# Three raw weight buffers from the first V pieces on, with the last block's tokens kept in DRAM

## The diff under test

The third raw buffer is used from the fourth V piece on (`P_RAW = P_ROUND`) and lies where the picks' transposed indices were. The last block's tokens `x_last`, which stood in that part of SBUF, are now computed into a place that the fourth row buffer also uses, stored to DRAM (512 KB) at once, and loaded from there into `held`, twice 512 KB, when the first block is finished. VectorE's copy of them into `held` is gone. The fourth gather waits for the store. The transposes of the last block come two slots later, and with them all its later steps.

```diff
-    X_TURNED_AT.append(ADDED_AT[-1] + 2)
+    X_TURNED_AT.append(ADDED_AT[-1] + 4)
...
-    wr.append(sb("wr2", [128, NPIECE, 128], F32, gl_at))
+    wr.append(sb("wr2", [128, NPIECE, 128], F32, rows_at))
...
-    x_last_at = (end - 4 * KD * C) // 64 * 64
-    assert gl_at + 4096 <= x_last_at
-    x_last = sb("x_last", [128, KD, C], F32, x_last_at)
+    x_last = sb("x_last", [128, KD, C], F32, gl_at - 4 * D + 2 * PC4)
...
-    P_RAW = 2 * HPV + STEADY
+    P_RAW = P_ROUND
...
         cover_store(3)
+        sp.wait_ge(S["alone_ready"], 7)
+        sp.dma_start(last_d, x_last[:, :, :]).then_inc(S["last_kept"], 16)
+
+        def x_last_load():
+
+            sp.wait_ge(S["last_kept"], 16)
+            sp.wait_ge(S["turned"], 2)
+            for c in range(2):
+                sp.dma_start(held[:, :].rearrange("p (k c t) -> p k c t", c=2, t=C)[:, :, c, :], last_d
+                             ).then_inc(S["last_kept"], 16)
+
         def load_ahead(slot_):
 
+            if slot_ == WIDE_AT[1] + 1:
+                x_last_load()
             p = 2 * HPV + slot_ + 4
             if p >= N_PIECES:
                 return
             q = raw_of(p)
-            if p == P_RAW + 2:
-                sp.wait_ge(S["m_lo"], KEPT)
             sp.wait_ge(S["lo_done"], p - 1 if p < P_RAW + 2 else p - 2)
...
             elif s == 3:
+                pool.wait_ge(S["last_kept"], 16)
                 for u in range(2):
                     pool.wait_ge(S[f"hid_kept{u}"], 16 * KEPT // 2)
...
-            else:
-                wait("alone_ready", 7)
-                wait("turned", 2)
-                dve.tensor_copy(held[:, :].rearrange("p (k c t) -> p k c t", c=2, t=C),
-                                x_last[:, :, :].unsqueeze(2).to_broadcast([128, KD, 2, C])
-                                ).then_inc(S["staged"], 1)
...
-                if b_ and slot_ == WIDE_AT[b_]:
-                    x_wide(b_)
...
                 if slot_ == TURNED_AT[b_]:
-                    pe.wait_ge(S["staged"], 2 * b_ + 2)
+                    pe.wait_ge(S["staged"], b_ + 2)
                     turned()
                 if b_ and slot_ == X_TURNED_AT[b_]:
-                    pe.wait_ge(S["staged"], 2 * b_ + 1)
+                    pe.wait_ge(S["last_kept"], 48)
                     pe.wait_ge(S["sums_added"], b_)
                     turned()
```

More of the change, by code:

```diff
@@ L148, in trunk_program @@
 def trunk_program(nc, x_in, w_in, vec_in, const_in, s0_in, keys_in, u_in, v_in, y_out, sp_out, ss_out, dnc_out, scc_out,
-                  qkv_d, z_d, o_d, half_d, sig_d, gates_d, hid_d):
+                  qkv_d, z_d, o_d, half_d, sig_d, gates_d, hid_d, last_d):
     base = -(-nc.sbuf_base // 64) * 64
@@ L208, in trunk_program @@
     sq = [r.take(f"sq{i}", [128, T]) for i in range(2)]
+    rst = r.take("rst", [128, T])
     nt = [r.take(f"nt{i}", [128, T]) for i in range(2)]
-    ms, rst = r.take("ms", [128, T]), r.take("rst", [128, T])
+    ms = r.take("ms", [128, T])
     r = Region(at["L"], end)
@@ L290, in trunk_program @@
     rows.append(sb("rows3", [128, D], F32, gl_at - 4 * D))
-    wr.append(sb("wr2", [128, NPIECE, 128], F32, gl_at))
+    wr.append(sb("wr2", [128, NPIECE, 128], F32, rows_at))
     assert r.pos <= gl_at - 4 * D
     cg = [sb(f"cg{i}", [128, TD], F32, gl_at - 4 * D + i * PC4) for i in range(2)]
-    x_last_at = (end - 4 * KD * C) // 64 * 64
-    assert gl_at + 4096 <= x_last_at
-    x_last = sb("x_last", [128, KD, C], F32, x_last_at)
+    x_last = sb("x_last", [128, KD, C], F32, gl_at - 4 * D + 2 * PC4)
+    assert 4 * KD * C + 2 * PC4 <= 4 * D
     assert 3 * 4 * D <= KD * 2 * TA * 4 and len(rows) == ROWS
@@ L341, in trunk_program @@
         pickT_done matched weighed onehots gmat_ps gmat_out gates_kept0 gates_kept1
-        gt_in0 gt_in1 hid_kept0 hid_kept1 gl_in0 gl_in1 m_done m_hi m_lo tails_kept y_kept waited gelu_done alone_ready staged turned row_in0 row_in1 row_in2 row_in3 row_done raw_full2 hid_done coef_step sums_added""".split()
+        gt_in0 gt_in1 hid_kept0 hid_kept1 gl_in0 gl_in1 m_done m_hi m_lo tails_kept y_kept waited gelu_done alone_ready staged turned row_in0 row_in1 row_in2 row_in3 row_done raw_full2 hid_done coef_step sums_added last_kept""".split()
     S = {n: nc.alloc_semaphore(n) for n in names}
@@ L1733, in collect, with x_wide @@
                 after(d)
[L1735 to L1741, removed]
-            else:
-                wait("alone_ready", 7)
-                wait("turned", 2)
-                dve.tensor_copy(held[:, :].rearrange("p (k c t) -> p k c t", c=2, t=C),
-                                x_last[:, :, :].unsqueeze(2).to_broadcast([128, KD, 2, C])
-                                ).then_inc(S["staged"], 1)
+        def x_wide():
+            dve.tensor_tensor(x_last[:, :, :], xa[:, :, TA - C:TA].bitcast(F32),
+                              xa[:, :, 2 * TA - C:2 * TA].bitcast(F32), ALU.add).then_inc(S["alone_ready"], 1)
+            dve.tensor_tensor(held[:, :].rearrange("p (k t) -> p k t", t=128), xa[:, :, 0:128].bitcast(F32),
+                              xa[:, :, TA:TA + 128].bitcast(F32), ALU.add).then_inc(S["staged"], 1)
         def dot(s, b_, j):
@@ L1801, in _ @@
         wait("weighed", TD // 4)
-        x_wide(0)
+        x_wide()
         kept_gated(0, 2)
@@ L2369 @@
                "half_s": (KD, 128, T), "sig_s": (KD, 128, T),
-               "gates_s": (NG, 128, NTB, G2 * TB), "hid_s": (KEPT, 128, TD)}
+               "gates_s": (NG, 128, NTB, G2 * TB), "hid_s": (KEPT, 128, TD), "last_s": (128, KD, C)}
     nc = bacc.Bacc("TRN2", target_bir_lowering=False, num_devices=1)
```

## The computation

```python
def peer(x, w_q, sub_keys, u_tab, v_tab):
    # x (576, 2048): 8 heads, product keys 128 x 128, 16 experts of 16384 per head and token
    ...
    def block_fn(args):
        xb, ib, gb = args
        hid = jax.nn.gelu(jnp.einsum('td,thkd->thk', xb, u_tab[ib]), approximate=False)
        return jnp.einsum('thk,thkd->td', hid * gb, v_tab[ib])

def trunk_layer(h, ...):
    mix, ... = token_mixers(rms_norm(h, norm1_g), ...)
    h = h + mix
    h = h + peer(rms_norm(h, norm2_g).reshape(b * t, d), peer_wq, peer_keys, peer_u, peer_v)
    return h, ...
# then a final rms_norm; everything in float32
```

## Baseline

| | before |
|---|---|
| median of three runs, us | 4426.16 (4426.12 to 4429.13) |
| the profiled execution's own time, us | 4437.7 |
| its span, us | 4435.9 |
| TensorE matmul busy | 4280.7 us, 97% |
| VectorE busy | 2552.9 us, 58% |
| GpSimd busy | 2657.0 us, 60% |
| mean DMA rate | 212 GB/s |

### One profiled run, no edit

How to read it: one execution, slowest core, us unless ns; L and a number is a source line. 1 busy time by engine, 2 the same in 40 slices (tenths; PEclk the granted TensorE clock), 3 DMA queues, 4 the chain that set the end, 5 groups by cost and what they waited for, 6 DMA issues and landing times.

```text
span 4435.9 us, 73784 instructions
## 1 busy us (share of the span) xinstructions
PE 4280.7 (97%) x29840; PEld 4208.9 (95%) x29840; DVE 2552.9 (58%) x3551; ACT 1100.8 (25%) x1850; POOL 2657.0 (60%) x1516
## 2 busy tenths in 40 slices
PE   6999999999999999899999888999999999999997
PEld 6999999999999999899888888999999999999997
DVE  6863433322234421699577577777777776677744
ACT  4541000011011100100077122332322332323323
POOL 3555444444445555455743656888787787787863
PEclk9999999999999999999999999999999999999998
DMA  3333222222333443222446677999999998999963
GB/s 112 98 104 107 74 77 76 88 93 88 100 122 120 142 137 102 77 91 86 129 159 201 226 279 286 394 386 387 368 390 389 389 385 332 387 385 367 391 250 119
DMA packets 271697, 941.53 MB, mean 212 GB/s; under 512 B 59984, under 2 KB 101200, under 8 KB 221264
## 3 DMA queue, kind: packets, MB, share of 16 engines
q1 hardware_dynamic: 216144, 535.08, 35.1%
q0 software_dynamic: 55296, 402.68, 22.7%
HBM read 879.12 MB, written 58.55 MB: 211 GB/s over the span
## 4 chain that ended last, share of the span: by engine, by line
PE 80%; DVE 10%; DMA 4%; issue 2%; POOL 2%; ACT 1%; DVEq 0%; SPq 0%; ACTq 0%; POOLq 0%
PE ps L1869 74%; DMA wr<-in_w 3%; PE aux L2024 3%; POOL wl L771 2%; PE aux L2190 1%; DVE ob L1669 1%; DMA gl<-hid_s 1%; PE ps L1901 1%; DVE ti L1591 0%; DVE mrall L1592 0%; DVE ti L1599 0%; DVE cand L1601 0%; DVE sel L1630 0%; ACT wh L1112 0%; DVE sel L1635 0%
## 5 line engine op out<-in xcount | busy, mean ns | idle before, releaser
L771 POOL TENSOR_TENSOR wl<-wr,wh 128x1024 fp32r<-128x1024 f32 x444 | 1066.9, 2403 | 422.8 <-ACT wh L1112 421.5
L1869 PE MATMUL ps<-xp,wh 128*128 128x384 f32 x4544 | 1173.9, 339 | 9.8 <-POOL wl L722 6.8
L1869 PE MATMUL ps<-yp,wh 128*128 128x384 f32 x4096 | 1061.9, 340 | 37.0 <-POOL wl L771 15.0
L720 POOL CAST wh<-wr 128x1024 fp32r<-128x1024 f32 x338 | 369.0, 1092 | 1214.5 <-PE ps L1869 666.5
L1869 PE MATMUL ps<-xh,wh 128*128 128x288 f32 x3296 | 991.4, 301 | 1.6 <-DVE yt L1489 1.6
L1869 PE MATMUL ps<-xl,wh 128*128 128x288 f32 x3296 | 972.5, 295 | 0.0
L1869 PE MATMUL ps<-xh,wl 128*128 128x288 f32 x3296 | 969.1, 294 | 0.0
L722 POOL TENSOR_TENSOR wl<-wr,wh 128x1024 fp32r<-128x1024 f32 x338 | 839.6, 2484 | 27.1
L1869 PEld LDWEIGHTS ps<-xp,wh 128*128 128x128 f32 x4544 | 805.2, 189 | 12.1 <-issue 10.3
L1869 PEld LDWEIGHTS ps<-yp,wh 128*128 128x128 f32 x4096 | 750.7, 190 | 42.1 <-POOL wl L771 17.2
L1869 PE MATMUL ps<-xp,wl 128*128 128x384 f32 x2272 | 762.8, 336 | 0.0
(11 more groups left out here) (295 smaller groups left out, 4382.6 us busy)
## 6 DMA issues: line engine op xcount, KB each, us to landing
wr<-in_w SPq DMA_DIRECT2D x786, 512.0 KB, 4.3
gates_s<-gbuf SPq DMA_DIRECT2D x8, 3072.0 KB, 11.8
gtile<-gates_s SPq DMA_DIRECT2D x32, 768.0 KB, 10.5
qkv<-qkv_s SPq DMA_DIRECT2D x9, 768.0 KB, 4.5
gl<-hid_s SPq DMA_DIRECT2D x32, 192.0 KB, 6.6
hid_s<-gl SPq DMA_DIRECT2D x28, 192.0 KB, 3.9
mg<-in_x SPq DMA_DIRECT2D x4, 1152.0 KB, 12.4
qkv_s<-lo SPq DMA_DIRECT2D x16, 288.0 KB, 3.0
```

The lines of the kernel that those rows point to most:

```text
L720: pool.tensor_copy(high[u][:, :, :], wr[u][:, :, :]).then_inc(S["hi_done"], 1)
L771: pool.tensor_tensor(wl[q][:, :, :], wr[r_][:, :, :], wh[q][:, :, :].bitcast(F32), ALU.subtract).then_inc(S["lo_done"], 1)
L1869: mm_ = pe.matmul(ps[slot][:, half, 0:moving.shape[1]], weights[w][:, t, :], moving, start=first and t == tiles_[0] and not more, stop=las ...
```

## Measured

The edit saved 0.75% of the run time.

| | before | after |
|---|---|---|
| median, us | 4427.65 (4 runs, 4426.12 to 4431.88) | 4394.26 (4 runs, 4391.87 to 4399.17) |
| the profiled execution's own time, us | 4437.7 | 4399.17 |
| its span, us | 4435.9 | 4397.4 |
| ratio after / before | | 0.9925, 95% interval 0.9909 to 0.994 |

The change makes the kernel 33.4 us faster by the medians. The profiled executions differ by 38.5 us in span.

A forecast was written before the change was run, and what follows sets the result against it. The weight load on two raw buffers was taken to hold the V stage, costing about 44 us, of which 18 would stay and 26 be gained: 4426 - 26 + 3 = 4403, shaded to 4402 us, between 4386 and 4418.

The forecast's parts named there:

- The main cause: V pieces on two raw buffers: the weight load holds the stage, and a third buffer should remove it from the path.
- The ceiling: V pieces on two raw buffers: about 44 us lost in 270 us against TensorE's later rate of 5.73 matmuls per us.
- what stays at the group ends: Loading, gating and splitting kept hidden values, with VectorE nearly the limit: 18 us not regained, about 3 us per group.
- the 3 us of costs in the sum: Store at the start with the fourth gather's wait, perhaps 2 us, and reload of the last block's tokens, 1 us.
- the shading: Last step of the forecast: the summed 4403 us was lowered to 4402 us.
- The two slots' delay: Last block's transposes and later steps, two slots later: claimed not to reach the kernel's end.

## Afterwards

### Why the prediction was right, and which term was too large

"The stretch" below is the time between two events that every kernel has: VectorE's first dot product with a gathered row, and its first gate product of group 8. It took 256.7 us before and 223.1 us after.

**The main cause, as forecast.** The prediction said that the weight load holds the V pieces on two raw buffers and that a third buffer takes it off the path. So it was. Before the change, 52 V pieces ran at the pace of their weight transfers. A buffer was refilled only when GpSimd had finished the piece in it. In the stretch a transfer landed in 6.3 us (median), the rounding took 1.07 us and GpSimd's subtraction 2.4 us, 9.8 us together, while TensorE at its later rate of 5.73 matmuls per us does the 48 matmuls of two pieces in 8.4 us; the stretch before took 10.0 us for 48 (1227 matmuls in 256.7 us). Between 2470 and 2800 us the rounding waited 50 times for a transfer before, 176.5 us in all, and 9 times after, 33.4 us. With the third buffer alone taken back to its late start and everything else of the change kept, the kernel took 0.9993 of the time before (0.9978 to 1.0008), against 0.9925 with it (0.9909 to 0.994). That is the cause of the 33 us. Started at half of the stage the third buffer brought 14.6 us. With two buffers and only half of each piece loaded, 22.6 us came back. Transfers did not become shorter with the third buffer: their median in the stretch went from 6.3 to 6.7 us. They became hidden behind TensorE's work.

**The ceiling was right.** The prediction put the loss at about 44 us in 270 us, against TensorE's later rate. Everything behind the V stage took the same time within 0.2 us, so no more than that and the start could be had.

**The term that was mis-sized: what stays at the group ends.** The prediction left 18 us there, about 3 us per group, with two reasons: TensorE's 13.0 us of waits for the split of the kept hidden values, and VectorE, whose 200 us of busy time would make it nearly the limit. In the same 270 us after the change 9.6 us were lost, so the gain was 43.8 - 9.6 = 34 us where the sum had 26. The forecast of 4402 us missed 4394 by 8 us in sum; that these are the same 8 is in part chance, as the 3 us of costs in the sum did not show either, the shading took off 1 us, and the kernel before was measured at 4427.65 and not 4426 us.

Both reasons for the 18 us failed. Between 2470 and 2800 us TensorE's waits for the split fell from 13.0 us in five to 4.3 us in one. And VectorE's busy time was taken as fixed per piece, which it is not: in the stretch the same 218 instructions took 194.5 us before and 168.0 us after. The gating product and the split of the kept values make up this difference. Over 2500 to 2770 us they took 33.8 + 40.7 us before and 16.8 + 28.8 us after, for 26 and 26 instructions before, 25 and 26 after. The rows of the kernel before, over 2500 to 2770 us (busy us, mean ns), are

```profile
L1700 DVE TENSOR_TENSOR yp<-gl,yp 128x384 fp32r<-128x384 f32 x26 | 40.7, 1564 | 16.0 <-ACT yp L1093 15.1
L1693 DVE TENSOR_TENSOR gl<-gl,gtile 128x384 f32<-128x384 f32 x26 | 33.8, 1301 | 13.9 <-DMA gl<-hid_s 13.9
```

and of the kernel after

```profile
L1712 DVE TENSOR_TENSOR yp<-gl,yp 128x384 fp32r<-128x384 f32 x26 | 28.8, 1106 | 0.1
L1705 DVE TENSOR_TENSOR gl<-gl,gtile 128x384 f32<-128x384 f32 x25 | 16.8, 673 | 0.0
```

The long ones are those that fall together with GpSimd's subtraction. In the kernel before, VectorE

```profile
2538.68 2.55 DVE L1693 TENSOR_TENSOR gl<-gl,gtile 128x384 f32<-128x384 f32 x1
...
2546.95 2.40 DVE L1700 TENSOR_TENSOR yp<-gl,yp 128x384 fp32r<-128x384 f32 x1 [3.04 <-ACT yp L1093]
```

and GpSimd

```profile
2538.41 2.40 POOL L771 TENSOR_TENSOR wl<-wr,wh 128x1024 fp32r<-128x1024 f32 x1
2546.59 2.35 POOL L771 TENSOR_TENSOR wl<-wr,wh 128x1024 fp32r<-128x1024 f32 x1 [5.78 <-ACT wh L1112]
```

start 0.27 and 0.36 us apart, and VectorE ends just after GpSimd does. Alone the same product takes 0.55 us. These two are the rule: of the 49 gating products and splits that the timeline lists in the stretch before, 30 took more than 0.6 us, and every one of the 30 ended 0.41 to 0.43 us after a subtraction of GpSimd ended, while the subtractions kept their 2.34 to 2.43 us. After the change it was 12 of 49. The Trainium skill's page "SBUF — State Buffer", section "Who interferes with whom", says that a VectorE instruction with two SBUF inputs contends with a GpSimd instruction that reads SBUF, and one with at most one SBUF input outside the 2-port modes does not. This trace agrees on both: the addition `mg<-mg,ps`, with one operand in PSUM, took 540 to 556 ns in all its 104 executions between 2500 and 2770 us of the kernel before.

One such meeting is also most of what is still lost after the change. VectorE's split began, GpSimd's two subtractions followed 0.26 us later, and VectorE ended 0.42 us after them. The split is

```profile
2646.39 5.34 DVE L1712 TENSOR_TENSOR yp<-gl,yp 128x384 fp32r<-128x384 f32 x1
```

and the subtractions

```profile
2646.65 4.66 POOL L783 TENSOR_TENSOR wl<-wr,wh 128x1024 fp32r<-128x1024 f32 x2
```

TensorE waited 4.29 us for this split, and right after it the granted clock was at the lower of its two levels, 1.2 GHz. Busy time around it and just behind it:

```profile
2640.00:2660.00 20.00, 15.71 (x75) 15.39 (x74) 15.00 (x14) 4.81 (x6) 9.13 (x5) 0.83 0.80 290
...
2652.00:2654.00 2.00, 2.00 (x7) 2.00 (x8) 2.00 (x2) 0.00 (x0) 0.00 (x0) 0.50 0.63 191
```

These 20 us hold 75 matmuls where 5.73 per us would be 115: 6.9 of the 9.6 us. So what remained was not 3 us at each group's end but one stall. The kernel with three buffers and the hidden values' loads moved one weight load later had no such stall, and its stretch was 217.0 us.

What fixes how often the two engines meet is not settled. Mean gating products of 673, 810 and 816 ns go with the three shortest stretches (223, 217 and 225 us), and 1111 to 1556 ns with the longer ones (231 to 257 us), over the two kernels and the five variants that were run. That is a correlation. One cause was tried: that with the third buffer the hidden values' loads leave earlier. Delaying them by one weight load with three buffers showed no cost (ratio 0.9925 again, 0.9906 to 0.9944), so it is not that. Steady arrival of the weights, which keeps the engines in step, would explain it, but no run separates it.

**The small terms.** The prediction charged 2 us for the store and the fourth gather's wait, and 1 us for the reload. GpSimd did wait 4.9 us for the store, but the kernel with the whole detour and a late third buffer took 0.9993 of the time before, with an interval that ends at 3.5 us more. The two halves of the reload landed in 4.8 and 6.3 us, and TensorE went through the last block's transposes without a wait, 1.75 us for each 16 of them both before and after. So both terms are too small to be seen. The two slots' delay did not reach the end: everything behind the V stage took the same time within 0.2 us.

**What the span shows beside this.** The profiled execution after was 4.7 us ahead already at the first dot product. The kernel with the late third buffer was too (2507.94 us against 2512.94), and it took the time of the kernel before. Of the two kernels with the old layout and start and half of each piece loaded, one reached it at 2506.99 and the other at 2512.32 us. So it does not go with the change, and is no part of the gain.

### What to carry to other kernels

Compare the refill cycle of a buffer (transfer, then every engine that still reads it) with the time in which the consumer uses up all the buffers, in the stage at hand. Here the first was longer (9.8 against 8.4 us), the DMA engines were idle a quarter of the time, and one more buffer gave back 34 of 44 lost us. A place in DRAM for data that rests for long was a way to get its space at a cost too small to be seen. When you work out which engine will be next to limit, don't scale its busy time as it stands: look at minimum and mean of the same instruction (0.55 and 1.30 us for the gating product here), as the surplus may be waiting that the change removes. When a stage has several suspects, move the change's start to its middle: the two halves of one trace then tell a rate from a head start.

### What the runs showed of the hardware

- A VectorE product of 128x384 with both inputs in SBUF took 0.55 us alone and up to 3.2 us in the stretch of the kernel before when GpSimd's 2.4 us subtraction ran beside it; where two subtractions ran back to back, one took 4.17 us (half of each piece loaded, subtractions 4.75 us) and one 5.34 us (kernel after, subtractions 4.66 us).
- It was VectorE that waited, even where it had started first: two products of the kernel before began 0.38 and 0.39 us ahead of a subtraction and took 3.2 us, ending 0.4 us behind it, while the subtraction took its usual 2.4 us.
- In the start both engines are slower beside each other: the staging of the first block's tokens on VectorE took 4.47, 3.13 and 4.47 us in three kernels with the old start, and 2.29, 2.29, 3.13 and 3.13 us in four with the new one, with GpSimd's rounding of a piece beside it taking 3.10 us in the kernel before and 2.51 us in the kernel after instead of its usual 1.04. The two kernels with 4.47 us are those that reached the first dot product 4 to 8 us later than the others.
- After a wait of 4.29 us TensorE's granted clock was 0.50 (1.2 GHz) from 2652 to 2656 us: 15 matmuls in 4 us, where the full stage does 23.
- Halving a weight load from 512 to 256 KB, with 2 KB instead of 4 KB per partition, cut its median landing over 2500 to 2770 us from 5.7 to 3.3 us, beside gathers of 1 MB.
- The two halves of the reload, 512 KB each in 256-byte runs on the SBUF side, landed in 4.8 and 6.3 us, about as long as the weight pieces with their 4 KB runs around them (3650 to 3750 us, median 6.2 us). I had taken such short runs for a risk.
